# Attention passes interleaved with the projections of v and u in a mixer stage

### Which function is being tuned?

```python
def gmlp_spatial_gate(u, v, w_s, b):
    u = gelu(u); v = gelu(v)
    v = (v - mean(v)) * rsqrt(var(v) + LN_EPS)          # by token and head
    s = einsum('hts,bcshd->bcthd', w_s * causal, v_chunks) + b   # two chunks of 128 tokens
    return u * s

def even_mixer(h, w_in, w_out, ...):
    z = h @ w_in
    u, v, q, kc, vc, ks, vs, kw, vw, gl = split(z)
    out_a = gmlp_spatial_gate(u, v, gm_w_s, gm_b)
    out_b = nsa_attention(rope(q), kc, vc, rope(ks), vs, rope(kw), vw, gl, ...)
    return concatenate([out_a, out_b], -1) @ w_out
```

### What was edited?

The passes begin right behind the gates' unit. After each of the passes 0 to 3 TensorE projects one of the units 6 to 9; ScalarE's unload of that unit and the next weights' high part stand behind that pass's exponentials, and VectorE's low part stands ahead of the next pass's factor and bias. The statistics of v stand ahead of `factor(2)` and `bias(3)`. The square root moves behind `exps(4)`, the normalisation of v behind `bias(5)`; MIX and OUT go from 3 and 5 to 5 and 7.

```diff
--- before.py
+++ after.py
@@ -1060,13 +1060,10 @@
             rope_turn(2)
             cmp_rotate()
             project(GLN)
-            project(VN)
-            project(VN + 1)
-            project(UN_)
-            slot(0)
-            project(UN_ + 1)
-            for s in range(1, PASSED + 3):
+            for s in range(PASSED + 3):
                 slot(s)
+                if VN + s < EA:
+                    project(VN + s)
                 if s == MIX:
                     mix()
                 if s == OUT:
@@ -1137,18 +1134,22 @@
             norm.scalar_start(act)
             make_high(1)
             norm.scalar(act)
-            for n in range(EA):
+            for n in range(VN):
                 unload(n)
                 make_high(n + 2)
                 if n == QN + 1:
                     cmp_gelu()
-            act.wait_ge(var_made.sem, var_made.base + 1)
-            nc.scalar.activation(mean(2), mean(1), ACT.Sqrt).then_inc(root_made.sem, 1)
             for s in range(PASSED + 2):
                 if s < PASSED:
                     exps(s)
                 if s >= 2:
                     take_probs(s - 2)
+                if VN + s < EA:
+                    unload(VN + s)
+                    make_high(VN + s + 2)
+                if s == MIX - 1:
+                    act.wait_ge(var_made.sem, var_made.base + 1)
+                    nc.scalar.activation(mean(2), mean(1), ACT.Sqrt).then_inc(root_made.sem, 1)
                 if s == MIX + 2:
                     for i in range(2):
                         gm_split(i)
@@ -1280,17 +1281,18 @@
             make_low(6)
             rope_add(2)
             cmp_rope()
-            for n in range(7, 10):
-                make_low(n)
-            gm_stats()
-            make_low(10)
+            make_low(VN + 1)
             bias(0)
-            gm_norm()
-            make_low(11)
             for s in range(1, PASSED + 1):
+                if VN + s + 1 < EB:
+                    make_low(VN + s + 1)
+                if s == 3:
+                    gm_stats()
                 factor(s - 1)
                 if s < PASSED:
                     bias(s)
+                if s == MIX:
+                    gm_norm()
                 if s == MIX + 1:
                     for b in range(2):
                         gm_gate(b)
@@ -1347,7 +1349,7 @@
     norm.advance()
 
 
-MIX, OUT = 3, 5
+MIX, OUT = 5, 7
 CMP_LEN, CMP_STRIDE, PITCH = 32, 16, 288
 NCMP = (T - CMP_LEN) // CMP_STRIDE + 1
```

### What does the profiler show before the change?

The page is one execution under the profiler, slowest core; times in us unless marked ns, Lnnn a source line. Parts: engine busy times, 40 slices in busy tenths (PEclk is TensorE's granted clock), DMA queues, the critical chain, the costliest instruction groups (busy, mean ns, idle before and its releaser), DMA issues. The chain is left out here.

```text
span 3517.7 us, 58010 instructions
## 1 busy us (share of the span) xinstructions
PE 3224.8 (92%) x22782; PEld 2959.7 (84%) x22782; DVE 2257.5 (64%) x2573; ACT 1803.0 (51%) x2244; POOL 206.5 (6%) x113
## 2 busy tenths in 40 slices
PE   6997899998898898988998989887999999999997
PEld 6986798996698898888997989785998998998985
DVE  3455445788545566556446565553888888888884
ACT  3444444332333355553343555634777777777773
POOL 0000000004100211011002020100000000000000
PEclk9998899999999899998999999997999999999998
DMA  4542255542255433334554334233999989989993
GB/s 157 186 185 87 96 185 188 181 177 84 96 181 186 150 136 121 132 108 156 180 182 140 133 121 143 96 132 134 345 347 342 349 342 340 350 342 344 345 341 114
DMA packets 97346, 699.74 MB, mean 199 GB/s; under 512 B 10928, under 2 KB 11440, under 8 KB 13488
## 3 DMA queue, kind: packets, MB, share of 16 engines
q1 hardware_dynamic: 97200, 697.68, 54.0%
HBM read 696.07 MB, written 1.05 MB: 198 GB/s over the span
## 5 line engine op out<-in xcount | busy, mean ns | idle before, releaser
L820 PE MATMUL ps<-act_high,weight_low 128*128 128x256 f32 x3104 | 887.9, 286 | 0.0
L820 PE MATMUL ps<-act_high,weight_high 128*128 128x256 f32 x2720 | 787.8, 290 | 43.7 <-DVE act_low L424 22.4
L820 PE MATMUL ps<-act_low,weight_high 128*128 128x256 f32 x2720 | 779.1, 286 | 0.0
L820 PE MATMUL ps<-weight_low,act_high 128*128 128x256 f32 (+1 forms) x2352 | 673.9, 287 | 0.0
L820 PE MATMUL ps<-weight_high,act_high 128*128 128x256 f32 (+1 forms) x2192 | 641.2, 293 | 13.2 <-DVE weight_low L3043 6.8
L820 PE MATMUL ps<-weight_high,act_low 128*128 128x256 f32 (+1 forms) x2192 | 628.0, 286 | 0.0
L820 PEld LDWEIGHTS ps<-act_high,weight_low 128*128 128x128 f32 x3104 | 605.9, 195 | 0.0
L820 PEld LDWEIGHTS ps<-act_high,weight_high 128*128 128x128 f32 x2720 | 532.1, 196 | 55.5 <-issue 20.6
L820 PEld LDWEIGHTS ps<-act_low,weight_high 128*128 128x128 f32 x2720 | 532.4, 196 | 2.3 <-issue 0.2
L820 PEld LDWEIGHTS ps<-weight_low,act_high 128*128 128x128 f32 x2352 | 454.1, 193 | 6.7 <-issue 1.0
L820 PEld LDWEIGHTS ps<-weight_high,act_high 128*128 128x128 f32 x2192 | 422.8, 193 | 27.6 <-issue 13.3
(11 more groups left out here) (439 smaller groups left out, 5170.2 us busy)
## 6 DMA issues: line engine op xcount, KB each, us to landing
ring<-in_l_w_in SPq DMA_DIRECT2D x90, 1024.0 KB, 4.8
ring<-in_l_moe_up SPq DMA_DIRECT2D x56, 1024.0 KB, 5.6
ring_more<-in_l_moe_gate SPq DMA_DIRECT2D x56, 1024.0 KB, 4.8
ring_more<-in_l_moe_up SPq DMA_DIRECT2D x56, 1024.0 KB, 5.9
vtm<-in_l_moe_down SPq DMA_DIRECT2D x56, 1024.0 KB, 4.8
merged<-in_l_moe_gate SPq DMA_DIRECT2D x55, 1024.0 KB, 4.8
ring<-in_l_moe_down SPq DMA_DIRECT2D x55, 1024.0 KB, 4.8
ring<-in_l_ffn_down SPq DMA_DIRECT2D x52, 1024.0 KB, 4.8
```

What stands on the lines that cost most here:

```text
L820: ins = nc.tensor.matmul(out, still[a], moving[b], start=first and n == 0, stop=last and n == 2, skip_group_check=True)
```

### What were the times without the change?

| what | before |
|---|---|
| runs | 3520.92, 3518.55 and 4540.57 us, median 3520.92 |
| the profiled execution's own time / its span | 3519.46 us / 3517.7 us |
| busy over the span: PE, PEld, DVE, ACT, POOL | 92%, 84%, 64%, 51%, 6% |
| 277.3 to 296.2 us (units 6, 7, 8): PE busy, granted clock | 18.90 of 18.90 us, 0.91 |
| 296.2 to 303.2 us (pass 0's scores, unit 9) | 6.69 of 7.00 us, 1.00 |
| 303.2 to 325.2 us (passes 1 to 3, the gate's products) | 11.05 of 22.00 us, 0.61 |
| 325.2 to 369.0 us (passes 4 to 11, unit 10) | 29.13 of 43.80 us, 0.77 |
| 369.0 to 392.0 us (last turns and attends, units 11 to 13) | 21.66 of 23.00 us, 0.84 |

### Faster or slower?

About level: a run takes 0.32% more time than it did.

| kernel | median | fast runs against the fast runs of before |
|---|---|---|
| before | 3521.4 us (8 runs) | 1 |
| after | 3532.4 us (8 runs, 3529.96 to 3533.89) | 1.0032, interval 1.002 to 1.0044 |

What follows compares the result with a forecast made beforehand. The stage was taken as bound by the passes' own chain, not TensorE: about 48 us where 47 before, then about 6.5 us more behind pass 3, so about 7 us slower, 3528 us, range 3511 to 3540.

Steps and rivals of the forecast that it cites:

- The chain's sum: Passes 0 to 3: two passes of 9 us, two of 11, 5.5 for v's statistics, 45.5 us in all.
- nothing is gained up to pass 3: Passes 0 to 3 with projections: about 48 us including pass 0's late start, where they took 47 before.
- The units' share: Behind pass 3: unit 11's weights (4.1 us) and the square root's two loads of 1.28, about 6.5 us more.
- The step that failed: Late passes: unit 10, moved behind pass 7, stalls them about as before; no size given.
- The rivals: Other causes of loss tested: place of gate and unit 10, table loads, TensorE's own pace; no chances given.
- The prediction's own way of not ending slower: Passes under projections at TensorE's pace of some 7 us, other work in its gaps: some 15 us won, 3506 us.

### Why was the prediction right, and where its size was off?

**The direction and the main cause.** The prediction was a loss of about 7 us, 3528 us, in a range that holds the measured 3532.4. Its reason was that the units of v and u bring their ScalarE and VectorE work (the unload, the next weights' high and low parts) into the chain from one pass's exponentials to the next pass's bias, the mask and maximum on VectorE. That is shown: with VectorE's order alone altered, so that each pass's factor and bias stand ahead of the next unit's low part and of v's statistics, the changed kernel fell from 3532.4 to 3516.7 us, 15.7 us, and ended 5 us below the kernel before. The order in which the work of the units and of the passes stands on VectorE is thus the main cause of the loss; placing projections between passes is not bad by itself. It is not the only cause: with the projections left ahead of the passes and only the gate's products and unit 10 moved two passes back, the kernel took 3528.0 us, and with only the units between the passes 3526.9 us. In the stage, from the gates' unload to the last split of the attention's output, the two parts cost 4.2 and 6.9 us, together the 11.1 by which the change lengthened it.

**The chain's sum.** The prediction put 9 us on a pass with 128 keys, 11 on one with 256, 5.5 more on the one with the statistics, and 4.1 on unit 11's weights behind them, 49.6 us from the exponentials of pass 0 to those of pass 4. The trace has 282.72 to 332.91, 50.2 us, but the agreement is partly luck: the four rounds, each from the exponentials of one pass to those of the next, took 11.7, 10.6, 17.0 and 10.9 us, and the last of them already holds unit 11's weights. The prediction counted these twice and took the first two rounds 4.3 us too short. The first was set not by this chain alone but by TensorE's first projection too, whose end ScalarE awaited: unit 6 ran from about 280.7 to 287.8. The claim that nothing is gained up to pass 3 held, 47.3 us from the gates' unit to the end of its exponentials against 47.1 before, and again by luck: its 48 us counted four rounds, where the trace has 5.9 us up to pass 0's exponentials, three rounds of 39.3 in all and 2.1 for pass 3's exponentials.

**The units' share.** Unit 11's weights (4.1 us) and the square root's two table loads (2.6) were to cost about 6.5 us more behind pass 3. After the change, the stretch from pass 3's exponentials to pass 4's took 10.9 us where it took 4.5, 6.4 more: the unload of unit 9 with its gelu stands in it beside the weights; the square root's stretch took 5.0 us where it took 3.8, 1.2 more. So the first term was too small and the second too large. With the units between the passes and the gate and unit 10 at their old places, the stage lost 6.9 us; there the square root stood in a wait for VectorE and cost nothing.

**The step that failed.** The prediction held that unit 10, moved behind pass 7, stalls the later passes about as it did before, and gave the move no price. After the change the stage from pass 5's exponentials on took 52.3 us instead of 48.9, 3.4 more; with the gate and unit 10 alone moved back, the whole stage took 106.4 us instead of 102.3. At pass 3 the gate's products had run while ScalarE worked on a 256-key pass, and held up one bias by 1.2 us; at pass 5 they stand ahead of scores that VectorE is already waiting for, with a wait of 3.9 us. Unit 10's stall stays, 8.0 us in place of 7.0. VectorE's waits for scores rose from 8.2 to 12.2 us in all, near the 4.2 us lost; other waits changed too, since unit 12's weights moved along with unit 10, and about cancel.

**The rivals.** Leaving out the gelu of u and v, and so eight table loads, gave back 2.5 us of the kernel's time and 4.9 us of the chain from pass 0 to pass 4: the switches are a term of the chain, but with all of them in place VectorE's order gave 15.7 us. The Trainium skill, page "ScalarE: Activation LUTs", section "What ACT_TABLE_LOAD costs", gives about 1283 ns for the load and 1380 ns for a drain, 2.66 us for a switch. The trace agrees with the load (1.28 us) but not with the total: a load begins within 0.02 us of the end of the exponentials' last record, the gelu starts 1.29 us after the load's start, and a switch cost 1.4 us. Beyond the first pass, TensorE's own pace did not set the passes: with its list unchanged, VectorE's order alone brought pass 3's exponentials from 322.0 to 305.1 us. The prediction's own way of not ending slower, passes under the projections at TensorE's pace of some 7 us and 3506 us in all, came partly true with that order: the first three rounds took 8.4, 6.7 and 7.6 us, and up to pass 4 the stage was 11.2 us ahead of the kernel before. Of these it lost 4.7 again behind the start of pass 4, where the square root and the gate's and unit 10's place still cost what they cost after the change, and so the stage ended 6.5 us below the kernel before and the kernel, at 3516.7 us, 5.

### What carries over to other kernels?

Filling TensorE's gaps with other work also puts that work's ScalarE and VectorE steps somewhere in their lists, and an engine that takes its list in order makes the next link of a chain wait for the filler's inputs too. Before interleaving, write down for each engine what stands between one link of the chain and the next; put the chain's own operations first and the filler's preparation behind them. And a block that costs little beside a long step of another engine can cost more two passes later, where the steps are short: here the bias behind the gate's products went from a wait of 1.2 us to one of 3.9.

### What did the runs show of the hardware that was not expected?

The same instructions ahead of the stage came out 3 us apart. The kernel with only the gate's products and unit 10 moved two passes back has the kernel before's lists up to pass 3, yet in its profiled execution the gates were unloaded at 280.65 us instead of 277.47. The window from 240 to 300 us, first of the kernel before, then of that kernel:

```profile
240.00:300.00 60.00, 60.00 (x509) 57.62 (x509) 26.70 (x26) 24.64 (x24) 3.85 (x3) 0.97 0.43 151
```

```profile
240.00:300.00 60.00, 60.00 (x481) 57.74 (x481) 23.24 (x21) 22.29 (x23) 3.84 (x3) 0.91 0.40 135
```

TensorE is busy all the time in both, but with a granted clock of 0.97 and of 0.91, and 509 and 481 products are recorded in it. This execution was the slowest of its ten (3533.17 us; their median is 3528.01). It is why the stage lengths above are counted from the gates' unload, and why the 2.4 us by which that kernel's loss exceeds its stage's are left open; its stage's own 4.2 us come from this one execution too. What sets the clock there was not tried.
